# Hybrid encoder trunk on one core: the first feed-forward's second step takes chunks 4 to 7 first, with new orders in the first step and in the split of the memory

### What does this kernel compute?

```python
D_MODEL, SEQ, N_MEM, D_FF = 1024, 256, 256, 2816

def swiglu_half_step(h, norm_g, w_gate_up, w_down):
    hn = rms_norm(h, norm_g)
    gate, up = jnp.split(hn @ w_gate_up, 2, axis=-1)
    return h + 0.5 * ((jax.nn.silu(gate) * up) @ w_down)

# memory_attention, cut: mem (1, 256, D_MODEL) is projected to keys and values
kv = rms_norm(mem, mem_norm_g) @ w_mem_kv
...
h = x
for i in range(2):
    ...
    h = swiglu_half_step(h, ffn1_norm[i], ffn1_w_gate_up[i], ffn1_w_down[i])
    ...   # mixer (pooling or banded attention) and memory_attention, then w_out
    h = swiglu_half_step(h, ffn2_norm[i], ffn2_w_gate_up[i], ffn2_w_down[i])
```

### What was edited?

The second step of the first feed-forward multiplies chunks 4 to 7 before 0 to 3, in both blocks, and their unit is loaded, cast and subtracted first. In the first step, VectorE subtracts chunk 2 ahead of the tokens' scaling, TensorE transposes both late token tiles together, takes the high products of chunks 3 and 4 ahead of their low ones, and runs chunks 5 to 7 of block 0 and then of block 1, where before chunk 5 was done in both blocks and the row scales were transposed ahead of the last piece. ScalarE empties block 0 right after the row sums and the first half of the new unit, and VectorE adds block 0 between the halves of that unit. In the second step the memory's parts are split ahead of the down unit's cast and subtraction. One of ten warming products moves from before the first transposes to behind them. The loops and the other three feed-forwards are as before.

```diff
--- before.py
+++ after.py
@@ -37,7 +37,7 @@
 NEG_INF = -1e30
 SM_SCALE = HD ** -0.5
 SLOTS = 3
-WARM_PRODUCTS = (7, 3)
+WARM_PRODUCTS = (6, 4)
 MAGIC = 1.5 * 2.0 ** 23
@@ -548,7 +548,7 @@
                 load_first(k)
             for name, n in STAGES:
                 if n == 0:
-                    load_gate_up(name, 1)
+                    load_gate_up(name, 1, (1, 0) if name == "ffn0" else (0, 1))
                     if name == "ffn0":
                         sp.dma_start(ycat[:, :, :], a["mem"][0].rearrange("(t p) d -> p t d", p=P)).then_inc(mem_landed, 16)
                     load_down(name, 0)
@@ -775,30 +775,35 @@
                 e0 = f * STEPS
                 def first_step():
-                    high(name, gate[0], 0, turn=1)
-                    if f > 0:
-                        scale_rows(f)
-                    parts(f, 0, 0)
                     if f == 0:
+                        parts(f, 0, 0)
+                        high(name, gate[1], 1, (1,), turn=1)
                         scale_rows(f)
                         act.wait_ge(gains_turned, 2)
                         nc.scalar.copy(gain_col[:, FIRST_GAINS * KC:GAINS * KC],
                                        ps[:, RS_BANK, S:S + (GAINS - FIRST_GAINS) * KC]).then_inc(gains_ready, 1)
-                    high(name, gate[1], 1, (0,), turn=1)
-                    silu(f, 0, 0)
-                    high(name, gate[1], 1, (1,), turn=1)
+                        high(name, gate[0], 0, (0,), turn=1)
+                        silu(f, 0, 0)
+                        high(name, gate[0], 0, (1,), turn=1)
+                    else:
+                        high(name, gate[0], 0, turn=1)
+                        scale_rows(f)
+                        parts(f, 0, 0)
+                        high(name, gate[1], 1, (0,), turn=1)
+                        silu(f, 0, 0)
+                        high(name, gate[1], 1, (1,), turn=1)
                     parts(f, 0, 1)
                     silu(f, 0, 1)
                 def step(c, mem=False):
                     actT_high(f, c - 1)
-                    high(name, UNIT[name, "down"], None, turn=c - 1)
-                    parts(f, c, 0)
-                    silu(f, c, 0)
                     if mem:
                         for t in range(NT):
                             for b in range(2):
                                 split("M", t, b)
+                    high(name, UNIT[name, "down"], None, turn=c - 1)
+                    parts(f, c, 0)
+                    silu(f, c, 0)
                     high(name, gate[0], 0, turn=c + 1)
                     high(name, gate[1], 1, turn=c + 1)
                     parts(f, c, 1)
@@ -923,14 +928,13 @@
             split_gained(1)
             split_first(1)
             high_first(2)
+            high_first(3)
             split("H0", 0, 1)
-            high_first(3)
             split("H0", 1, 1)
-            high_first(4)
-            high_first(5)
+            for k in range(4, KC):
+                high_first(k)
             row_sum("H0", 0)
-            high_first(6)
-            high_first(7)
+            high("ffn0", UNIT["ffn0", 1], 1, (0,), turn=1)
             row_sum("H0", 1)
             def sines():
@@ -1134,7 +1138,7 @@
                 scale(name, t, b)
                 split(name, t, b)
-            def sums(f, c, fb):
+            def adds(f, c, fb):
                 bank = GU_BANK + 2 * fb
                 n = (f * STEPS + c) * 2 + (fb + 1)
@@ -1143,10 +1147,16 @@
                                         ALU.add).then_inc(gate_summed, 1)
                 nc.vector.tensor_tensor(act_f[:, fb, :], ps[:, bank + 1, 0:S], act_f[:, fb, :],
                                         ALU.add).then_inc(up_summed, 1)
+
+            def gate_scale(f, c, fb):
                 if isinstance(c, int) and c == 0:
                     dve.wait_ge(rs_ready, f + 1)
-                dve.wait_ge(gate_summed, n)
+                dve.wait_ge(gate_summed, (f * STEPS + c) * 2 + (fb + 1))
                 nc.vector.tensor_tensor(silu_g[:, fb, :], silu_g[:, fb, :], rs_rows, ALU.mult).then_inc(gate_ready, 1)
+
+            def sums(f, c, fb):
+                adds(f, c, fb)
+                gate_scale(f, c, fb)
             def gated(f, c, fb):
                 dve.wait_ge(silu_ready, (f * STEPS + c) * 2 + (fb + 1))
@@ -1178,23 +1188,31 @@
                 e0 = f * STEPS
                 def first_step():
-                    low(name, gate[0], 0, turn=1)
-                    sums(f, 0, 0)
-                    low(name, gate[1], 1, (0,), turn=1)
-                    gated(f, 0, 0)
-                    low(name, gate[1], 1, (1,), turn=1)
+                    if f == 0:
+                        low(name, gate[1], 1, (0,), turn=1)
+                        adds(f, 0, 0)
+                        low(name, gate[1], 1, (1,), turn=1)
+                        gate_scale(f, 0, 0)
+                        low(name, gate[0], 0, turn=1)
+                        gated(f, 0, 0)
+                    else:
+                        low(name, gate[0], 0, turn=1)
+                        sums(f, 0, 0)
+                        low(name, gate[1], 1, (0,), turn=1)
+                        gated(f, 0, 0)
+                        low(name, gate[1], 1, (1,), turn=1)
                     sums(f, 0, 1)
                     gated(f, 0, 1)
                 def step(c, mem=False):
                     act_low(actT_lo, e0 + c - 1)
-                    low(name, UNIT[name, "down"], None, turn=c - 1)
-                    sums(f, c, 0)
-                    gated(f, c, 0)
                     if mem:
                         for t in range(NT):
                             for b in range(2):
                                 split("M", t, b)
+                    low(name, UNIT[name, "down"], None, turn=c - 1)
+                    sums(f, c, 0)
+                    gated(f, c, 0)
                     low(name, gate[0], 0, turn=c + 1)
                     low(name, gate[1], 1, (0,), turn=c + 1)
                     sums(f, c, 1)
@@ -1428,12 +1446,12 @@
             scale_first(1)
             split_gained(1)
             split_first(1)
+            low_first(2)
             scale("H0", 0, 1)
-            low_first(2)
+            scale("H0", 1, 1)
             split("H0", 0, 1)
-            scale("H0", 1, 1)
+            split("H0", 1, 1)
             low_first(3)
-            split("H0", 1, 1)
             low_first(4)
             low_first(5)
             low_first(6)
@@ -1619,7 +1637,7 @@
                         mm = pe.matmul(dst[:, :, tokens], wh, both[:, k, :, tokens], start=False, stop=True)
                 return mm
-            def first_piece(k, blocks):
+            def first_high(k, blocks):
                 s, _ = FIRST_UNIT[k // 4]
                 if blocks[0] == 0:
@@ -1637,6 +1655,10 @@
                         cols = slice(j * FB + fb * P, j * FB + (fb + 1) * P)
                         pe.matmul(ps[:, GU_BANK + 2 * fb + j, :], w_hi[s][:, k % 4, cols],
                                   both[:, k, :, :].rearrange("p c t -> p (c t)"), start=k == 0, stop=False)
+
+            def first_low(k, blocks):
+
+                s, _ = FIRST_UNIT[k // 4]
                 if blocks[0] == 0:
                     if k % 2:
                         pe.wait_ge(lo_ready[s], k % 4 // 2 + 1)
@@ -1652,24 +1674,29 @@
                 if blocks == (0,) and k == KC - 1:
                     mm.then_inc(gu_done, 1)
+            def first_piece(k, blocks):
+                first_high(k, blocks)
+                first_low(k, blocks)
+
             def first_step():
                 first_piece(0, (0, 1))
                 turn_first(0, 1)
                 turn_first(1, 1)
                 first_piece(1, (0, 1))
                 turn_h("H0", 0, 1)
+                turn_h("H0", 1, 1)
                 first_piece(2, (0, 1))
-                turn_h("H0", 1, 1)
-                for k in range(3, KC - 2):
-                    first_piece(k, (0, 1))
-                first_piece(KC - 2, (0,))
-                first_piece(KC - 1, (0,))
-                first_piece(KC - 2, (1,))
+                first_high(3, (0, 1))
+                first_high(4, (0, 1))
+                first_low(3, (0, 1))
+                first_low(4, (0, 1))
+                for fb in range(2):
+                    for k in range(5, KC):
+                        first_piece(k, (fb,))
                 pe.wait_ge(gains_landed[1], 16 * (len(GAIN_ROWS) - 1))
                 pe.transpose(ps[:, RS_BANK, S:S + (GAINS - FIRST_GAINS) * KC], gain_rows[1],
                              ident[0:(GAINS - FIRST_GAINS) * KC, 0:(GAINS - FIRST_GAINS) * KC]).then_inc(gains_turned, 1)
                 turn_scales(0, "H0")
-                first_piece(KC - 1, (1,))
             def three(dst, x_hi, x_lo, wh, wl, start, stop):
@@ -1713,16 +1740,14 @@
                 gate = UNIT[name, "gate"]
                 c0 = f * STEPS
-                def gate_up(c, fb, hook=None):
```

(12 more changed lines are left out.)

### Where does the old version spend its time?

How to read it: one execution, slowest core, us unless ns; L and a number is a source line. 1 busy time by engine, 2 the same in 40 slices (tenths; PEclk the granted TensorE clock), 3 DMA queues, 4 the chain that set the end, 5 groups by cost and what they waited for, 6 DMA issues and landing times.

```text
span 925.1 us, 15140 instructions
## 1 busy us (share of the span) xinstructions
PE 916.2 (99%) x5076; PEld 775.4 (84%) x5076; DVE 633.3 (68%) x967; ACT 500.2 (54%) x748; POOL 50.6 (5%) x85
## 2 busy tenths in 40 slices
PE   8999999999999999999999999999999999999998
PEld 5888888888888888888888888888877788888887
DVE  5866566586667856666777856666878777565664
ACT  6744454465646454454465545445676565454542
POOL 2020020003000000000000000000121000000000
PEclk9999999999999999999999999999999999999999
DMA  8877656547146656556465765665444277566551
GB/s 249 299 226 232 193 168 215 183 136 227 48 129 197 221 182 202 188 174 206 137 186 179 230 198 166 217 187 173 149 134 122 62 228 227 181 187 198 169 172 46
DMA packets 136867, 167.03 MB, mean 181 GB/s; under 512 B 10776, under 2 KB 101632, under 8 KB 136832
## 3 DMA queue, kind: packets, MB, share of 16 engines
q1 hardware_dynamic: 135472, 164.67, 56.2%
q0 software_dynamic: 1184, 1.83, 0.8%
q10 hardware_dynamic: 176, 0.07, 0.0%
HBM read 165.48 MB, written 1.05 MB: 180 GB/s over the span
## 4 chain that ended last, share of the span: by engine, by line
PE 94%; DVE 3%; ACT 1%; issue 1%; POOL 0%; ACTq 0%; POOLq 0%
PE ps L1616 29%; PE ps L1617 17%; PE ps L1786 8%; PE ps L1784 8%; PE ps L1782 8%; PE ps L1676 5%; PE ps L1678 5%; PE ps L1677 5%; PE ps L1619 4%; PE ps L1574 1%; DVE w_lo L1058 1%; PE ps L1966 1%; PE ps L1911 0%; PE ps L1880 0%; PE ps L2008 0%
## 5 line engine op out<-in xcount | busy, mean ns | idle before, releaser
L1616 PE MATMUL ps<-mainT,w_hi 128*128 128x512 f32 x1206 | 425.8, 395 | 1.0 <-DVE gate_up_f L1144 1.0
L1058 DVE TENSOR_TENSOR w_lo<-w_raw,w_hi 128x1024 fp32r<-128x1024 f32 x296 | 350.7, 1221 | 42.2 <-ACT w_hi L678 41.8
L1617 PE MATMUL ps<-mainT,w_lo 128*128 128x256 f32 x1378 | 372.0, 280 | 0.0
L678 ACT CAST w_hi<-w_raw 128x1024 fp32r<-128x1024 f32 x296 | 299.5, 1047 | 31.0 <-PE ps L1619 11.3
L1616 PEld LDWEIGHTS ps<-mainT,w_hi 128*128 128x128 f32 x1206 | 226.1, 188 | 51.7 <-DVE gate_up_f L1144 1.2
L1617 PEld LDWEIGHTS ps<-mainT,w_lo 128*128 128x128 f32 x1378 | 260.1, 189 | 7.1
L733 ACT COPY gate_up_f<-ps 128x512 f32<-128x512 f32 x88 | 51.2, 582 | 111.6 <-PE ps L1619 106.2
L1142 DVE TENSOR_TENSOR gate_up_f<-ps,gate_up_f 128x256 f32<-128x256 f32 x88 | 37.2, 423 | 98.3 <-ACT gate_up_f L733 98.2
L1782 PE MATMUL ps<-w_hi,actT_hi 128*128 128x512 f32 x320 | 98.7, 390 | 0.4 <-DVE sideT_lo L1096 0.4
L1786 PE MATMUL ps<-w_hi,actT_lo 128*128 128x512 f32 x320 | 98.9, 390 | 0.0
L1784 PE MATMUL ps<-w_lo,actT_hi 128*128 128x512 f32 x320 | 98.8, 390 | 0.0
(11 more groups left out here) (224 smaller groups left out, 838.4 us busy)
## 6 DMA issues: line engine op xcount, KB each, us to landing
w_raw<-in_ffn_w_gate_up_dram SPq DMA_DIRECT2D x352, 256.0 KB, 4.0
w_raw<-in_ffn_w_down_dram SPq DMA_DIRECT2D x176, 256.0 KB, 3.4
w_raw<-in_w_in_dram SPq DMA_DIRECT2D x32, 256.0 KB, 3.4
w_raw<-in_w_out_dram SPq DMA_DIRECT2D x32, 256.0 KB, 3.3
w_raw<-in_w_mem_kv_dram SPq DMA_DIRECT2D x16, 256.0 KB, 3.2
w_raw<-in_w_kv_dram SPq DMA_DIRECT2D x8, 256.0 KB, 3.4
ycat<-in_mem_dram SPq DMA_DIRECT2D x1, 1024.0 KB, 7.5
out_dram<-h SPq DMA_DIRECT2D x4, 256.0 KB, 2.0
```

The lines of the kernel that those rows point to most:

```text
L678: ins = nc.scalar.copy(half(w_hi[s], b), half(w_raw[s], b))
L1058: ins = nc.vector.tensor_tensor(half(w_lo[s], b), half(w_raw[s], b), half(w_hi[s], b).bitcast(F32), ALU.subtract)
L1616: pe.matmul(dst[:, :, tokens], wh, both[:, k, :, tokens], start=start, stop=False)
L1617: mm = pe.matmul(dst[:, 0, tokens], wl, both[:, k, 0, tokens], start=False, stop=False)
```

### What were the times without the change?

| | before |
|---|---|
| time, median of 3 runs | 926.96 us (926.58 to 927.10) |
| profiled execution's own time | 926.93 us |
| its span | 925.1 us |
| granted TensorE clock | 0.999 |
| PE busy | 916.2 us (99% of the span) |
| DVE (VectorE) busy | 633.3 us (68%) |
| ACT (ScalarE) busy | 500.2 us (54%) |
| chain that ended last | PE 94%, DVE 3%, ACT 1%, issue 1% |
| PE busy from 0 to 4 us, and from 4 to 8 us | 2.68 us, 2.97 us |
| PE busy from 12 to 14 us, and from 14 to 16 us | 1.67 us, 1.54 us |
| PE busy from 20 to 24 us | 2.95 us |
| PE busy from 36 to 40 us | 3.60 us |

### Faster or slower?

New time over old: 0.9968, so close to no change.

| | before | after |
|---|---|---|
| time, median of 8 runs each | 926.97 us (926.53 to 927.10) | 923.93 us (923.71 to 924.15) |
| ratio | 1 | 0.9968, 95% interval 0.9959 to 0.9977 |
| profiled execution's own time | 926.93 us | 923.91 us |
| its span | 925.1 us | 922.0 us |
| first main product starts | 7.51 us | 6.78 us |

The account below looks back on a forecast made before the run. TensorE, busy 99% of the span, was taken as the bound. Terms 1.0 + 0.8 + 0.4 + 0.7 + 0.1 - 0.3 made 2.7 us at best; 2.3 us was taken, giving 924.6 us, range 923.7 to 926.0 us.

Parts of the forecast that it names:

- TensorE bounds the kernel, and a saving in the first 40 us reaches the end: Whole kernel: TensorE is busy 99% of the span, so short waits saved in the first 40 us reach the end unshortened.
- The second step's wait, 1.0 us: Start of second step: block 0's adds fall between two halves of subtractions, about 2 us earlier; the 1.0 us wait goes.
- The first step's two waits, 0.8 us and their restarts, less 0.3 us of a new wait: First step: two low products' 0.8 us wait for VectorE goes or is mostly covered; late tokens' parts cost perhaps 0.3 us.
- The warming product, 0.1 us: Kernel start: the moved product, 0.45 us long, may bring first transposes forward; counted 0.1 us, as weights and tokens are landing.
- The memory's split, 0.4 us and a restart: Before the down product: memory's parts split first are ready in time, removing a 0.4 us wait; the down unit just is.
- The 0.4 us taken off the best sum of 2.7 us: Second step: 2.3 us taken instead of 2.7 us, as chunks 0 to 3 are subtracted barely before TensorE reaches them.
- The way to a slower kernel: Chunk 0's half late by two subtractions: TensorE stands 2.4 us there and at the down product, 929.1 us; slower 0.04.
- Four restarts, 0.7 us: After the four waits: low products took 0.75 us behind a wait, 0.47 us without; four waits add an estimated 0.7 us.

### Why was the prediction right, and which terms were mis-sized?

The change made the kernel 3.04 us faster, 923.93 us for 926.97 us. The main cause is that TensorE, which is busy for 99% of the span, lost its four waits for VectorE in the first 38 us: 1.05 us at the start of the second step, 0.33 and 0.46 us for low weight parts in the first step, and 0.41 us for the memory's parts before the first down product. Two waits of 0.31 and 0.41 us in the first step came in their place, and each wait that went took its restart with it. In the traces 1.36 us are gained up to chunk 5 of the first step, 1.28 us more up to the second step and 0.41 us more up to the first down product, 3.05 us together. The forecast was 924.6 us, in a range of 923.7 to 926.0 us: the result lies 0.23 us from the range's lower end, and the forecast saving of 2.3 us was 0.7 us too small.

- **TensorE bounds the kernel, and a saving in the first 40 us reaches the end.** Right. The first down product came 3.05 us earlier (34.22 for 37.27 us), and the span ended 3.1 us earlier.
- **The second step's wait, 1.0 us, goes, since block 0 is added between two halves of a unit.** Right. In the traces the stretch from chunk 5 to this step became 1.28 us shorter: the wait of 1.05 us, and 0.2 us that a wait takes beyond its idle time. With only the second step's unit order put back (a unit is four chunks of 128 weight rows; chunks 0 to 3 come first again, and block 0 is added behind a whole unit) the wait returned with 0.70 us and the kernel took 924.86 us, 0.93 us more. The adds came 3.6 us earlier (the last started at 19.60 us for 23.18 us), not the forecast 2 us, which changed nothing, as TensorE then came last.
- **The first step's two waits, 0.8 us and their restarts, less 0.3 us of a new wait.** Right in kind: both went, and a new one of 0.41 us for the late tokens' parts came. One of 0.31 us for the tokens' landing was not forecast. With the orders of chunks 2 to 4 and of the late tokens alone put back the kernel took 924.82 us, 0.89 us more, where these terms made 0.85 to 1.0 us, depending on how much of the 0.7 us for four restarts is given to these two. The agreement is in part luck: in that trace 0.29 us of the 0.89 us is a later start of the first main product, and the stretch that these terms describe lost 0.60 us.
- **The warming product, 0.1 us, since tokens and weights are still landing.** Right for the changed kernel: with seven warming products ahead of the first transposes and three behind them again, it took 923.90 us, which can't be told from 923.93 us, nor from the forecast 0.1 us. The two profiles alone mislead here, since the first main product starts 0.73 us earlier in the changed one. Chunk 4 starts at 14.2 to 14.6 us in all four kernels with the new chunk order, with first main products from 6.57 to 7.09 us. Two rows of work lead to it, one from chunk 3's landing (11.74 us in the changed kernel), and one from ScalarE's cast of chunk 2 at 10.38 us, which waited for a landing too; they end within 0.1 us of each other. In the kernel before, ScalarE waited for neither of these two landings, and six products ahead and four behind were worth 0.37 us (926.53 us; the interval of the ratio reaches 1, but the second step started 0.49 us earlier). The earlier start and the chunk order share one gain: chunk 5 came 1.36 us earlier with both, 1.21 us with the other parts of the change without the moved warming product, and 0.48 us with that product moved alone.
- **The memory's split, 0.4 us and a restart.** Right as a term of the kernel before: alone it gave 0.56 us (926.34 us; the interval of the ratio reaches 1, but the trace shows the wait gone). It says too little of what the split does. Put back in the changed kernel it cost 2.11 us (926.04 us): TensorE then stood 1.80 us before the down product. The rest of the change brings TensorE to that point about 2.5 us earlier (34.22 us for the 36.67 us that the split alone had given), but VectorE's low part of the first activations, with which its work of the second step opens, only 1.0 us (28.16 for 29.17 us), so that all but 0.9 us of the gain would have been lost there.
- **The 0.4 us taken off the best sum of 2.7 us, since chunks 0 to 3 would be subtracted barely in time.** This term was mis-sized most. VectorE began that unit at 22.75 us and TensorE would have reached chunk 0 at about 23.9 us; chunk 0's high product began 0.46 us behind the high product before it, where 0.35 to 0.36 us is usual, so 0.1 us was lost and not 0.4. The way to a slower kernel, TensorE standing 2.4 us there and again before the down product, did not come.
- **Four restarts, 0.7 us.** This term was not well founded. The two durations it names, 0.75 us for four low products behind a wait and 0.47 us without, differ by 0.28 us, which for four waits would be 1.1 us; and the restarts of the new waits were left out.

The sum without the deduction, 2.7 us, is 0.3 us short of the measured 3.04 us. The rest lies in the first step: start, chunk order and their share of the restarts made 0.95 to 1.1 us in the forecast, and the traces show 1.36 us at chunk 5. How much of the 3.04 us hangs on the order of blocks in chunks 5 to 7 was not run by itself. With the second step's unit order back and the block order kept, VectorE's adds followed its subtractions without a pause, as before, so the block order did not shorten that wait. In the changed kernel ScalarE copies block 0 at 18.64 us, right behind its last product; in the old order of blocks that product, and so the adds, would come about 0.7 us later and end near 20.7 us, still ahead of TensorE's 21.01 us (an estimate).

### What carries over to other kernels?

Price a reordering at the engine that comes last, at each meeting point (where one engine needs another's result) in turn: the memory's split, which removes a wait of 0.41 us in the old trace, was worth 0.56 us alone and 2.11 us as the last part of the change, since everything that speeds up TensorE ahead of a meeting makes the wait there longer by what the other engine doesn't gain. Split long blocks on the helper engine where a short operation that frees a bank can go between the halves. Don't book an earlier start as a gain before looking for the landing that the next products need: the first main product started 0.73 us earlier in the changed kernel's profile, and with the warming product put back the time was the same.

### What did the runs show of the hardware?

The start of the main products differs between profiles of kernels whose first microseconds are the same. The four transposes of the first tokens took, with six warming products ahead, 0.82 us in the changed kernel, 1.11 us with the unit order or the chunk order back, and 0.66 us with the memory's split back; the first main product started at 6.78, 7.08, 7.07 and 6.57 us. The warming products of 512 columns first stand 0.43 us apart, which is 1.2 GHz, and later 0.21 us, which is 2.4 GHz. In the kernel before they stood 0.43 us apart up to the one at 3.85 us, and the step to 0.21 us came behind 5.54 us; in the changed one the closer spacing was there from 4.86 us on. Single products of the changed kernel:

```profile
3.43 0.63 PE L2034 MATMUL ps<-probs 128*128 128x512 bf16 x1
...
4.86 0.38 PE L2034 MATMUL ps<-probs 128*128 128x512 bf16 x1
```

The granted clock in the view by stretches reads 1.00 over all of this, so here it is the spacing that tells. TensorE had been at work since 1.32 us in each of them. The Trainium skill, in "TensorE: Matmul & The Clock Gate", section "What's actually happening", says that the point at which the clock is released varies from run to run, because the activity window is free-running and does not reset when a kernel starts. These profiles agree: the closer spacing was there from 4.65 us on with the memory's split back and only behind 5.54 us with the unit order back, and the first main product moved by 0.51 us between kernels with the same beginning.

A product behind a wait costs more than the wait: four low products that took 0.47 us of the chain in a running stream took 0.75 us behind a wait, and the down product's first pair showed 0.70 us behind one and 0.62 to 0.63 us without. In the timeline the four low products last 0.63 to 0.64 us in a running stream and 0.74 to 0.75 us behind a wait. So 0.11 us of the 0.28 us is slower work, and the other 0.17 us is overlap with the products ahead, which a wait takes away and which the idle time of the wait does not count.
